# Cache rows made in B's up projection, B's residual in and out over 24 units, h2 of B in the last eleven, B's x asked for piece by piece

## The chip, the cores and the metric

The kernel runs on the 8 cores of one Trainium2 chip. Each core works on its own share, and no core waits for another; they share only the memory behind them. The metric is the device time of the slowest core in microseconds (us). Each core has TensorE (PE in the profile), VectorE (DVE), ScalarE (ACT), GpSimd (POOL) and SyncE (SP), which only issues transfers here. Transfers issued by POOL go through the software queue, those of SP through the hardware queue; both end on the same 16 DMA engines of the core.

## The reference, cut to what matters

One decoder layer, for new sequences and for sampled tokens:

```
h = rms_norm(x, norm_mix_pre);  proj = h @ w_in          # -> gate u, gate v, SSD z, SSD x/B/C, dt
v = layer_norm(gelu(a_v), ln_g, ln_b)                    # rows of the last chunk are an output (chunk_v)
mix = concat([gate_out, ssm_out]) @ w_out
x = x + rms_norm(mix, norm_mix_post)                     # "x1"
h2 = rms_norm(x, norm_ffn_pre)
up = causal_conv3(h2 @ w_up);  g, u = split(up)
f = (gelu(g) * u) @ w_down
y = x + rms_norm(f, norm_ffn_post)
```

D_MODEL is 2048, the feed-forward width 5632. A core has 1024 prompt positions and 128 sampled tokens. The cache rows of the change are `chunk_v`: normalised v times `ln_g` plus `ln_b`.

## The kernel before, in words

Everything is feature-major: 128 features on the partitions, tokens along the row. The tokens of a core are worked in two groups: A (510 outputs) and B (642: 514 prompt positions and 128 sampled). The five engine programs walk through one list of stages, of which the change concerns

- `wA`: output projection of A, 16 units f (L820 to L866), each with one 1 MB slot of `w_out`. Meanwhile ScalarE and VectorE make the norm of B's input `x` (`act_nsq`, `dve_nadd`, `dve_nout`) in three pieces: B,0 and B,1 of 256 tokens, asked for by SP in four transfers each (`sp_x`, L2296), and B,2, the sampled tokens (`xsm`). Piece 0 is squared in units 0 to 3, piece 1 in units 5 to 8, piece 2 in units 10 to 13, and TensorE takes a mean (L401) after units 4, 9 and 14.
- `wB`: output projection of B, 16 units. VectorE makes `h2` of A in it from `x1` read back (`x_A`). SP and POOL make the cache rows: for each of 8 blocks r SP loads three 256 KB pieces into `cvs[r % 2]` (L2393), POOL multiplies and adds (L2224, L2226), SP stores (L2397). POOL does block r in unit 7 + r, just behind the weight load of that unit.
- `uA`, `dA`, `uB`, `dB`: up and down projection of A, then of B. The up projection has 44 units c; unit c of A is 32 matmuls of 512 columns (L885) on one 1 MB slot of `w_up`.

Weights go through a ring of four slots in an order written out once. `pool_load` (L2080) issues the load of slot j when TensorE has finished slot j - 4, and it stands in POOL's program in front of POOL's other work of the same unit. So whatever POOL waits for in unit c delays the load for unit c + 5. At the end of every stage each engine drains and signals (L337 is in these waits).

The residual of B runs inside `uA`: VectorE scales block f of `mo` (`dve_xn`, L1873), POOL adds the input row block `xr` (`pool_x1`, L2134), SP stores the sum to `x_B` (L2409) and loads the block f + 3 into the ring of three `xr` buffers (L2405); ScalarE squares it (`act_sqx`), VectorE accumulates (`dve_accx`). Then comes a mean on TensorE (L867) after unit 25, the root on ScalarE in unit 26, and `dve_h2B` for block c - 28 in units 28 to 43. Block f of the residual is handled in unit 4 + f (VectorE, POOL), 6 + f (ScalarE), 8 + f (accumulation). `h2` of B is first read in `uB`.

`uB` handles the output of A in its units 4 to 19 (`pool_y`, stores `yTa`); after that SP waits for the end of the stage.

Of the kernel before, what the change touches and what calls it, by code (L numbers as in the profile page):

```python
# [98 lines left out]
def emit(nc, tables, strict):  # L99
# [175 lines left out]
    wv = [place(43.0625 + 4 * r, "wv", [128, 1024]) for r in range(4)]  # L275
    cvs = [place(6 * i, "cvs", [128, 3, 512]) for i in range(2)]
    hx = place(162.5, "hx", [128, 16, 3], BF16)
# [592 lines left out]
    CB = 6  # L870

    def pe_up(pe, g):
        h = h2[g]
        for c in range(44):
            W = pe_w(pe)
            for z in range(2):
                for ck, (c0, n, o0, npr, s) in enumerate(UCH[g]):
                    bk = pe_bank(pe, 6, de, "fconv", g, c, z, ck)
                    if c == 0 and z == 0 and ck == 0:
                        pe.wait_ge(dq.h, dq.of("h2", g, 7))  # L880
                    for k in range(16):
                        kk = z * 16 + k
                        if c == 0 and z == 0 and ck == 0 and k >= 8:
                            pe.wait_ge(dq.h, dq.of("h2", g, k))
                        o = pe.matmul(bk[:, 0:n], W[:, kk * 128:(kk + 1) * 128], h[:, k, c0:c0 + n],  # L885
                                      start=(k == 0), stop=(k == 15))
                    o.then_inc(mm.h, mm.ev("up", g, c, z, ck))
            pe_wdone()
            if g == "A" and c == 1:
                pe_chain_mean(pe, "B", "m")  # L890
            if g == "A" and c == 25:
                pe_chain_mean(pe, "B", "x")
            if g == "B" and c == 1:
                pe_chain_mean(pe, "A", "f")
# [459 lines left out]
    def act_up(a, g):  # L1354
        for c in range(44):
            q = c % 2
            if c == 2:
                act_chain_rs(a, *(("B", "m") if g == "A" else ("A", "f")))
            if g == "A" and c == 26:
                act_chain_rs(a, "B", "x")  # L1360
            for z in range(2):
                ch = c + 44 * z
                for ck, (c0, n, o0, npr, s) in enumerate(UCH[g]):
                    w = npr + (128 if s else 0)
                    a.wait_ge(mm.h, mm.of("up", g, c, z, ck))
                    if c >= 2 and ck == 0:
# [6 lines left out]
                         ).then_inc(aq.h, aq.ev("fg", g, c))  # L1373
            if g == "A" and 6 <= c < 22:
                act_sqx(a, "B", c - 6)

    def act_down(a, g):
# [3 lines left out]
        else:  # L1381
            a.wait_ge(y_out.h, y_out.of("A", 15))

        def evac(f, ck):
# [525 lines left out]
    def dve_up(v, g):  # L1910
# [39 lines left out]
        for c in range(44):  # L1950
# [4 lines left out]
            if g == "A":  # L1955
                if 4 <= c < 20:
                    dve_xn(v, "B", c - 4)
                if 8 <= c < 24:
                    dve_accx(v, "B", c - 8)
                if c >= 28:  # L1960
                    dve_h2B(v, c - 28)
            else:
# [254 lines left out]
    def pool_wout(pl, g):  # L2217
        for f in range(16):
            pool_load(pl)
            if g == "B" and 7 <= f < 15:  # L2220
                r = f - 7
                b = cvs[r % 2]
                pl.wait_ge(cv_in[r % 2].h, cv_in[r % 2].of(r))
                pl.tensor_tensor(b[:, 0, :], b[:, 0, :], b[:, 1, :], MUL).then_inc(po.h, po.ev())  # L2224
                pl.wait_ge(po.h, po.n)
                pl.tensor_tensor(b[:, 0, :], b[:, 0, :], b[:, 2, :], ADD).then_inc(po.h, po.ev("cv", r))  # L2226

    def pool_up(pl, g):
        for c in range(44):
            pool_load(pl)  # L2230
            if g == "A" and 4 <= c < 20:
                pool_x1(pl, "B", c - 4)
            if g == "B" and 4 <= c < 20:
                pool_y(pl, "A", c - 4)

    def pool_y(pl, g, f):
# [73 lines left out]
    def sync_prog(s):  # L2310
# [14 lines left out]
        s.wait_ge(sx.h, sx.of("gs", "A", 15))  # L2325
        sp_x(s, "B", 0)
        sp_x(s, "B", 1)
        s.wait_ge(dq.h, dq.of("hT", "B", 0))
# [52 lines left out]
        for f in range(16):  # L2381
            if f >= 4:
                s.wait_ge(dq.h, dq.of("h2", "A", f - 4))
            s.dma_start(out=x1A[f % 4][:, :], in_=x1d["A"][f, :, :]).then_inc(xr_in[f % 4].h, xr_in[f % 4].dma("h2", f))
        s.wait_ge(de.h, de.of("mixg", "B", 15))
        s.wait_ge(cvx_out.h, cvx_out.of("all"))
        for r in range(10):
            if r < 8:
                if r >= 2:
                    s.wait_ge(cv_out[r % 2].h, cv_out[r % 2].of(r - 2))  # L2390
                for x, src in ((0, cvx_d[r // 4, :, (r % 4) * 512:(r % 4 + 1) * 512]), (1, lnrep_d[0, r % 4, :, :]),
                               (2, lnrep_d[1, r % 4, :, :])):
                    s.dma_start(out=cvs[r % 2][:, x, :], in_=src).then_inc(cv_in[r % 2].h, cv_in[r % 2].dma(r))  # L2393
            if 1 <= r <= 8:
                k = r - 1
                s.wait_ge(po.h, po.of("cv", k))
                s.dma_start(out=o_cv["ps"[k // 4]][:, k % 4, :], in_=cvs[k % 2][:, 0, :]  # L2397
                            ).then_inc(cv_out[k % 2].h, cv_out[k % 2].dma(k))

# [13 lines left out]
        for f in range(20):  # L2413
# [5 lines left out]
            if f >= 4:  # L2419
                s.wait_ge(po.h, po.of("y", "A", f - 4))  # L2420
                s.dma_start(out=yT["A"][f - 4, :, :], in_=fo["A"][:, f - 4, :]).then_inc(y_out.h, y_out.dma("A", f - 4))
        s.wait_ge(de.h, de.of("fconv", "B", 43, 1, 1))
        s.dma_start(out=o_fconv_p[:, :, :], in_=hist_f[:, :, :]).then_inc(misc_out.h, misc_out.dma("fconv"))
# [184 lines left out]
```

## Time and profile before

| | |
|---|---|
| runs of the kernel | 2812.86 us median of 3 (2631.25, 2812.86, 2946.97) |
| the profiled execution | 2642.97 us, span 2641.4 us on core 3 |
| spans of the 8 cores in it | 2619.6 to 2641.4 us; cores 1, 3, 4 and 5: 2641.3, 2641.4, 2639.7, 2639.8 |
| granted TensorE clock in it | 0.947 to 0.954 of full |
| PE / DVE / ACT / POOL busy | 88% / 50% / 34% / 25% of the span |
| stage wB / uA / dA / uB / dB on core 3 | about 1366-1532 / 1532-1882 / 1882-2036 / 2036-2424 / 2424-2620 us |

The shares are means over stages with different limits; the stage list tells which rows belong to which work. The profiled execution lies near the fastest of the three runs, and two of the three are far above it.

### The profile page before, as it was taken

To read this page: it belongs to the slowest core of one execution; us is meant where nothing else is said; L and a number is where in the kernel's file an instruction comes from. 1 tells how busy PE (TensorE), PEld (TensorE's weight loads), DVE (VectorE), ACT (ScalarE), POOL (GpSimd) and SP (SyncE) were. 2 spreads that over 40 slices of the span, in tenths; PEclk is the share of its full clock that TensorE was granted. 3 is DMA by queue.
4 is the path that set the end of the run, shared out by engine and by line. 5 is a ranking of instruction groups with operands and counts; after the bars stand their busy time and mean duration, and the time that the engine had idled before them with its cause. 6 is when DMAs were issued, how large, how long until landed. Compare 5 with 4: busy or idle time off the path is not lost.

```text
span 2641.4 us, 44765 instructions; the slowest of 8 cores (2619.6 to 2641.4 us)
## 1 busy us (share of the span) xinstructions
PE 2328.0 (88%) x15905; PEld 1486.6 (56%) x15905; DVE 1319.7 (50%) x2867; ACT 886.4 (34%) x1528; POOL 658.2 (25%) x718
## 2 busy tenths in 40 slices
PE   3887999979978899966679979799999999999996
PEld 1466886557436565543446634344444777776774
DVE  3667434874226826775432126556301787775003
ACT  2655532551215524543212123233211433332111
POOL 0336422540003814533330221200010111000003
PEclk8999998999989999997879989899999999999998
DMA  8676693346975873348976889999889898666964
GB/s 206 123 147 116 111 160 66 65 81 122 194 141 120 187 134 65 65 140 216 237 189 127 188 170 178 190 179 165 169 154 162 143 179 154 117 126 121 204 121 124
DMA packets 86569, 386.71 MB, mean 146 GB/s; under 512 B 9552, under 2 KB 20048, under 8 KB 58448
## 3 DMA queue, kind: packets, MB, share of 16 engines
q0 software_dynamic: 39888, 268.58, 59.6%
q1 hardware_dynamic: 46464, 115.27, 14.2%
q8 instruction: 131, 2.15, 0.3%
q14 instruction: 86, 0.70, 0.1%
HBM read 609.32 MB, written 43.07 MB: 247 GB/s over the span
## 4 chain that ended last, share of the span: by engine, by line
PE 61%; DMA 16%; DVE 9%; issue 6%; ACT 4%; POOL 2%; SPq 1%; POOLq 1%; DVEq 0%; ACTq 0%
PE psum L885 22%; PE psum L909 12%; PE psum L466 7%; PE psum L549 5%; PE psum L832 4%; DMA t_sj<-sstT 4%; DMA t_xr<-xrb 3%; PE psum L596 3%; PE psum L772 2%; DMA t_x1r<-x_A 2%; DMA t_cvs<-lnrep 2%; DMA t_xst<-xsm 2%; DMA o_sst_s<-t_sj 1%; DMA t_xst<-xl 1%; PE psum L926 1%
## 5 line engine op out<-in xcount | busy, mean ns | idle before, releaser
L885 PE MATMUL psum<-t_h,t_wslot 128*128 128x512 bf16 (+2 forms) x4224 | 705.1, 329 | 34.4 <-DMA t_wslot<-w_up 33.6
L885 PEld LDWEIGHTS psum<-t_h,t_wslot 128*128 128x128 bf16 x4224 | 412.0, 98 | 327.7 <-issue 58.6
L1368 ACT ACTIVATE t_fa<-psum,t_cpk 128x510 f32<-128x510 f32 (+2 forms) x264 | 176.5, 670 | 440.8 <-PE psum L885 333.8
L909 PE MATMUL psum<-t_actT,t_wslot 128*128 128x321 bf16 (+1 forms) x1936 | 321.9, 328 | 1.7 <-DVE t_fa L1934 0.9
L832 PE MATMUL psum<-t_mix,t_wslot 128*128 128x321 bf16 (+1 forms) x1536 | 259.5, 332 | 6.5 <-ACT t_accw L1326 3.1
L909 PEld LDWEIGHTS psum<-t_actT,t_wslot 128*128 128x128 bf16 x1936 | 188.4, 97 | 135.2 <-issue 2.5
L1923 DVE SCALAR_TENSOR_TENSOR t_fa<-psum,t_cpk,t_fa 128x510 f32<-128x510 f32 (+2 forms) x264 | 151.0, 572 | 224.1 <-ACT t_fa L1368 224.1
L832 PEld LDWEIGHTS psum<-t_mix,t_wslot 128*128 128x128 bf16 x1536 | 152.0, 99 | 112.5 <-issue 8.6
L1974 DVE TENSOR_TENSOR t_accf<-t_accf,t_sqf 128x510 f32<-128x510 f32 (+2 forms) x32 | 23.2, 726 | 316.8 <-ACT t_sqf L1392 316.8
L2090 POOL TENSOR_TENSOR t_cacc<-t_cacc,t_caccb 128x512 f32<-128x512 f32 (+2 forms) x88 | 116.4, 1323 | 237.9 <-DVE t_caccb L1516 140.2
L2080 POOL DMA_DIRECT2D t_wslot<-w_up x88 | 48.0, 546 | 450.9 <-PE psum L885 419.7
L1934 DVE SCALAR_TENSOR_TENSOR t_fa<-psum,t_cpk,t_fa 128x510 f32<-128x510 f32 (+2 forms) x264 | 150.5, 570 | 18.7 <-DVE t_fa L1923 0.5
L466 PE MATMUL psum<-t_hL,t_wslot 128*128 128x512 bf16 (+2 forms) x960 | 151.8, 317 | 0.0
L1516 DVE SCALAR_TENSOR_TENSOR t_cacc<-psum,t_cpk,t_cacc 128x512 f32<-128x512 f32 (+2 forms) x88 | 65.9, 748 | 147.8 <-ACT t_caccb L1069 109.3
L466 PE MATMUL psum<-t_hB,t_wslot 128*128 128x322 bf16 (+1 forms) x768 | 111.1, 304 | 17.2 <-DVE t_sconv L1534 17.2
L1388 ACT COPY t_fo<-psum 128x321 f32<-128x321 f32 (+1 forms) x48 | 23.0, 479 | 304.5 <-PE psum L909 284.0
L466 PEld LDWEIGHTS psum<-t_hL,t_wslot 128*128 128x128 bf16 x960 | 94.5, 100 | 45.4 <-issue 4.3
L1064 ACT ACTIVATE t_cacc<-psum,t_cpk 128x512 f32<-128x512 f32 (+2 forms) x88 | 70.8, 804 | 138.8 <-PE psum L466 138.8
L2080 POOL DMA_DIRECT2D t_wslot<-w_down x64 | 33.8, 528 | 333.4 <-PE psum L909 274.9
L466 PEld LDWEIGHTS psum<-t_hB,t_wslot 128*128 128x128 bf16 x768 | 74.2, 98 | 54.3 <-issue 23.6
L1847 DVE TENSOR_TENSOR t_accw<-t_accw,t_sqw 128x512 f32<-128x512 f32 (+1 forms) x30 | 24.7, 822 | 142.7 <-ACT t_sqw L1326 142.6
L772 PE MATMUL psum<-t_hB,t_wslot 128*128 128x320 bf16 x512 | 93.9, 346 | 0.0
(305 smaller groups left out, 3549.4 us busy)
## 6 DMA issues: line engine op xcount, KB each, us to landing
t_wslot<-w_up POOLq DMA_DIRECT2D x88, 1024.0 KB, 11.6
t_wslot<-w_in POOLq DMA_DIRECT2D x76, 1024.0 KB, 9.7
t_wslot<-w_down POOLq DMA_DIRECT2D x64, 704.0 KB, 7.5
t_wslot<-w_out POOLq DMA_DIRECT2D x32, 1024.0 KB, 13.7
t_wslot<-w_v POOLq DMA_DIRECT2D x16, 1024.0 KB, 10.0
t_sj<-sstT SPq DMA_DIRECT2D x32, 512.0 KB, 6.2
o_sst_s<-t_sj SPq DMA_DIRECT2D x32, 512.0 KB, 9.1
t_xst<-xl SPq DMA_DIRECT2D x16, 512.0 KB, 14.6
```

What stands on the lines that cost most here:

```text
L466: o = pe.matmul(psf[:, r0:r0 + n], W[:, (half * 16 + k) * 128:(half * 16 + k + 1) * 128], H[g][:, k, c0:c0 + n], start=(k == 0), stop=(k = ...
L549: o = pe.matmul(bk[:, 0:n], W[:, kk * 128:(kk + 1) * 128], H[g][:, k, c0:c0 + n], start=(k == 0), stop=(k == 15))
L596: o = pe.matmul(bk, h[:, k, c0:c0 + 128], W[:, (k % 8) * 512:(k % 8 + 1) * 512], start=(k == 0), stop=(k == 15))
L772: o = pe.matmul(bk[:, 0:n], W[:, kk * 128:(kk + 1) * 128], H[g][:, k, c0:c0 + n], start=(k == 0), stop=(k == 15))
L832: o = pe.matmul(bk[:, 0:n], W[:, k * 128:(k + 1) * 128], mix[g][:, k, c0:c0 + n], start=(i == 0), stop=(i == 31))
L885: o = pe.matmul(bk[:, 0:n], W[:, kk * 128:(kk + 1) * 128], h[:, k, c0:c0 + n], start=(k == 0), stop=(k == 15))
L909: o = pe.matmul(bk[ck][:, 0:n], W[:, k * 128:(k + 1) * 128], actT[g][:, kk, c0:c0 + n], start=(kk == 0), stop=(kk == 43))
L1368: a.activation(fa[q][z][:, o0:o0 + w], pb("fconv", g, c, z, ck)[:, 2:2 + w], AF.Identity, bias=fcw[:, ch, 3:4], scale=fcw[:, ch, 2:3]).the ...
L1923: v.scalar_tensor_tensor(out, bk[:, 1:1 + npr], w(1), out, MUL, ADD).then_inc(dq.h, dq.ev())
L1934: o = v.scalar_tensor_tensor(out, bk[:, 0:npr], w(0), out, MUL, ADD)
L2080: pl.dma_start(out=wslot[j % NSLOT][:, 0:n], in_=din[w][idx, :, :]).then_inc(wload[j % NSLOT].h, wload[j % NSLOT].dma(j))
L2090: pl.tensor_tensor(cacc[u % 3][:, o:npr], cacc[u % 3][:, o:npr], caccb[g][u % 2][:, o:npr], ADD).then_inc(po.h, po.ev("conv", g, c))
```

## The change

1. The making of the cache rows leaves `wB` on POOL and on SP. It is now in `uB`: a function `pool_cv(r)` called in units 24, 26, ... 38, behind the weight load of the unit; the SP part comes after the stores of A's output. The buffers `cvs` move from KB 0 to KB 89 (where A's output lay), so SP first waits for `y_out` of A, and ScalarE at the start of `dB` waits for the last two stores.
2. The residual blocks of B are handled in the units of `X1B`, `{4 + 3*f//2: f}`: 16 blocks in units 4, 5, 7, 8, ... 26 in place of 4 to 19; squares two units later, accumulation four units later. The mean moves from behind unit 25 to behind unit 31, the root from 26 to 32.
3. `h2` of B is made in units 33 to 43, one or two blocks each, in place of one each in 28 to 43.
4. In `wA` SP waits until piece B,0 of x has landed before it asks for B,1.

```diff
-    cvs = [place(6 * i, "cvs", [128, 3, 512]) for i in range(2)]
+    cvs = [place(89 + 6 * i, "cvs", [128, 3, 512]) for i in range(2)]
...
+    X1B = {4 + 3 * f // 2: f for f in range(16)}
...
-            if g == "A" and c == 25:
+            if g == "A" and c == 31:
                 pe_chain_mean(pe, "B", "x")
...
-            if g == "A" and c == 26:
+            if g == "A" and c == 32:
                 act_chain_rs(a, "B", "x")
...
-            if g == "A" and 6 <= c < 22:
-                act_sqx(a, "B", c - 6)
+            if g == "A" and c - 2 in X1B:
+                act_sqx(a, "B", X1B[c - 2])
...
             a.wait_ge(y_out.h, y_out.of("A", 15))
+            for i in range(2):
+                a.wait_ge(cv_out[i].h, cv_out[i].of(6 + i))
...
-                if 4 <= c < 20:
-                    dve_xn(v, "B", c - 4)
-                if 8 <= c < 24:
-                    dve_accx(v, "B", c - 8)
-                if c >= 28:
-                    dve_h2B(v, c - 28)
+                if c in X1B:
+                    dve_xn(v, "B", X1B[c])
+                if c - 4 in X1B:
+                    dve_accx(v, "B", X1B[c - 4])
+                if c >= 33:
+                    for f in range((c - 33) * 16 // 11, (c - 32) * 16 // 11):
+                        dve_h2B(v, f)
...
     def pool_wout(pl, g):
         for f in range(16):
             pool_load(pl)
-            if g == "B" and 7 <= f < 15:
-                r = f - 7
-                b = cvs[r % 2]
-                pl.wait_ge(cv_in[r % 2].h, cv_in[r % 2].of(r))
...
     def pool_up(pl, g):
         for c in range(44):
             pool_load(pl)
-            if g == "A" and 4 <= c < 20:
-                pool_x1(pl, "B", c - 4)
+            if g == "A" and c in X1B:
+                pool_x1(pl, "B", X1B[c])
             if g == "B" and 4 <= c < 20:
                 pool_y(pl, "A", c - 4)
+            if g == "B" and 24 <= c < 40 and c % 2 == 0:
+                pool_cv(pl, c // 2 - 12)
+
+    def pool_cv(pl, r):
+
+        b = cvs[r % 2]
+        pl.wait_ge(cv_in[r % 2].h, cv_in[r % 2].of(r))
+        pl.tensor_tensor(b[:, 0, :], b[:, 0, :], b[:, 1, :], MUL).then_inc(po.h, po.ev())
+        pl.wait_ge(po.h, po.n)
+        pl.tensor_tensor(b[:, 0, :], b[:, 0, :], b[:, 2, :], ADD).then_inc(po.h, po.ev("cv", r))
...
         sp_x(s, "B", 0)
+        for k in range(4):
+            s.wait_ge(x_in[0][k].h, x_in[0][k].of("B", 0))
         sp_x(s, "B", 1)
```

The SP loop of the cache rows (`for r in range(10)`, with its loads, its wait for POOL and its stores) is unchanged in itself; it moves from in front of B's residual loads to behind the stores of `yTa`, and its first wait, for the end of B's gate stage, becomes one for `y_out` of A.

## Rows read from the trace of the kernel before

**Rows 1.** Windows of core 3 by stage (columns as in its first line).

```profile
core 3: us, PE busy (x) PEld busy (x) DVE busy (x) ACT busy (x) POOL busy (x), PEclk, DMA share, GB/s
...
1532.00:1882.00 350.00, 320.76 (x1416) 141.59 (x1416) 193.97 (x264) 110.25 (x158) 52.81 (x65) 0.95 0.96 172
...
2036.00:2424.00 388.00, 387.11 (x2820) 272.30 (x2820) 293.74 (x933) 140.07 (x225) 42.73 (x61) 1.00 0.77 138
```

**Rows 2.** Timeline of PE, core 3, end of wB to dA (start, length, work, idle before).

```profile
1509.42 17.71 PE L832 MATMUL psum<-t_mix,t_wslot 128*128 128x321 bf16 x128 [1.43 <-DMA t_wslot<-w_out]
1532.06 15.77 PE L885 MATMUL psum<-t_h,t_wslot 128*128 128x512 bf16 x64 [4.93 <-DMA t_wslot<-w_up]
1547.66 1.25 PE L867 MATMUL psum<-t_accw,t_c 128*128 128x321 f32 x4
1556.79 16.81 PE L885 MATMUL psum<-t_h,t_wslot 128*128 128x512 bf16 x64 [7.88 <-DMA t_wslot<-w_up]
...
1712.96 43.17 PE L885 MATMUL psum<-t_h,t_wslot 128*128 128x512 bf16 x192 [7.33 <-DMA t_wslot<-w_up]
...
1757.05 124.48 PE L885 MATMUL psum<-t_h,t_wslot 128*128 128x512 bf16 x576
1882.32 152.80 PE L909 MATMUL psum<-t_actT,t_wslot 128*128 128x510 bf16 x704 [0.79 <-issue]
```

**Rows 3.** Who waited for whom, core 3 (us in total, times, longest).

```profile
POOL t_mo L2134 <- DMA t_xr<-xrb: 77.4, 9, 15.4
POOL t_cvs L2224 <- DMA t_cvs<-lnrep: 70.9, 7, 16.3
...
PE psum L885 <- DMA t_wslot<-w_up: 33.6, 9, 7.9
```

**Rows 4.** Timeline of POOL at the border of wB and uA.

```profile
1522.38 0.59 POOL L2080 DMA_DIRECT2D t_wslot<-w_up  x1
...
1553.45 0.59 POOL L2080 DMA_DIRECT2D t_wslot<-w_up  x1
1567.55 1.58 POOL L2080 DMA_DIRECT2D t_wslot<-w_up  x3 [13.51 <-PE psum L885]
```

**Rows 5.** Two more windows of core 3, same columns: residual in uA, late uB.

```profile
1590.00:1725.00 135.00, 117.71 (x516) 51.15 (x515) 80.65 (x108) 42.26 (x62) 32.45 (x32) 0.94 1.00 185
...
2240.00:2400.00 160.00, 160.00 (x1169) 112.73 (x1168) 119.08 (x387) 56.46 (x92) 9.50 (x18) 1.00 0.65 121
```

**Rows 6.** Transfers: issues, KB each, median us from issue to landing.

```profile
t_wslot<-w_up POOLq DMA_DIRECT2D x88, 1024.0 KB, 11.6
...
t_xr<-xrb SPq DMA_DIRECT2D x16, 321.0 KB, 20.0
x_B<-t_mo SPq DMA_DIRECT2D x16, 321.0 KB, 29.7
...
t_cvs<-lnrep SPq DMA_DIRECT2D x16, 256.0 KB, 9.9
```

**Rows 7.** Landing of w_up: issued at 1580-1730, 1780-1850, 2220-2400 us.

```profile
DMA to landing us min/median/max: 13.2/18.9/27.5
...
DMA to landing us min/median/max: 8.5/9.8/13.3
...
DMA to landing us min/median/max: 6.5/8.5/9.6
```

**Rows 8.** SP queue: its wait after A's output, until the end of uB.

```profile
SPq L2422 <- DVE t_fcv L1941: 208.2, 1, 208.2
```

**Rows 9.** wA: x of B, issued 656.0-658.1, then 658.1-660.1; ACT; PE.

```profile
DMA to landing us min/median/max: 9.7/11.4/13.4
...
DMA to landing us min/median/max: 13.4/25.2/42.2
...
701.33 1.06 ACT L992 ACTIVATE t_nq<-t_xst 128x1024 f32<-128x1024 f32 x1
...
777.09 2.04 PE L401 MATMUL psum<-t_nq,t_c 128*128 128x128 f32 x8 [12.58 <-DVE t_nq L1465]
```

More of the change, by code:

```diff
@@ L2219, in pool_wout @@
             pool_load(pl)
-            if g == "B" and 7 <= f < 15:
-                r = f - 7
-                b = cvs[r % 2]
-                pl.wait_ge(cv_in[r % 2].h, cv_in[r % 2].of(r))
-                pl.tensor_tensor(b[:, 0, :], b[:, 0, :], b[:, 1, :], MUL).then_inc(po.h, po.ev())
-                pl.wait_ge(po.h, po.n)
-                pl.tensor_tensor(b[:, 0, :], b[:, 0, :], b[:, 2, :], ADD).then_inc(po.h, po.ev("cv", r))
     def pool_up(pl, g):
@@ L2384, in sync_prog @@
             s.dma_start(out=x1A[f % 4][:, :], in_=x1d["A"][f, :, :]).then_inc(xr_in[f % 4].h, xr_in[f % 4].dma("h2", f))
[L2385 to L2398, printed above, removed]
         s.wait_ge(dq.h, dq.of("h2", "A", 15))
@@ L2421, in sync_prog @@
                 s.dma_start(out=yT["A"][f - 4, :, :], in_=fo["A"][:, f - 4, :]).then_inc(y_out.h, y_out.dma("A", f - 4))
+        s.wait_ge(y_out.h, y_out.of("A", 15))
+        s.wait_ge(cvx_out.h, cvx_out.of("all"))
+        for r in range(10):
+            if r < 8:
+                if r >= 2:
+                    s.wait_ge(cv_out[r % 2].h, cv_out[r % 2].of(r - 2))
+                for x, src in ((0, cvx_d[r // 4, :, (r % 4) * 512:(r % 4 + 1) * 512]), (1, lnrep_d[0, r % 4, :, :]),
+                               (2, lnrep_d[1, r % 4, :, :])):
+                    s.dma_start(out=cvs[r % 2][:, x, :], in_=src).then_inc(cv_in[r % 2].h, cv_in[r % 2].dma(r))
+            if 1 <= r <= 8:
+                k = r - 1
+                s.wait_ge(po.h, po.of("cv", k))
+                s.dma_start(out=o_cv["ps"[k // 4]][:, k % 4, :], in_=cvs[k % 2][:, 0, :]
+                            ).then_inc(cv_out[k % 2].h, cv_out[k % 2].dma(k))
         s.wait_ge(de.h, de.of("fconv", "B", 43, 1, 1))
```

## The prediction

> **What bounds the kernel now.** I read the stage windows first [rows 1]. In uB TensorE is busy 387.11 of 388 us at granted clock 1.00 (the 2.4 GHz level), so work can be put beside it for nothing as long as nothing stops it. In uA it is busy 320.76 of 350 us at clock 0.95 while the DMA engines are busy 0.96 of the time: that stage is near the limit of its transfers, and there something can be won. Then the timeline of PE [rows 2]: units without a gap run at 124.48 us for 576 matmuls, 18 units, 6.92 us a unit. 44 units and two means of 1.25 us would be 306.8 us. From 1532.06 to 1881.5 us (the first matmul of dA less its 0.79) uA took 349.5, so 42.7 us too much. In front of it stand 4.93 us without weights, and 1.43 in the last units of wB. **49.0 us** is all that can be won here. The list of waits [rows 3] splits it: 33.6 us in nine waits of uA for w_up, with the 1.43 it is 35.0 us idle. The other 14.0 us are matmuls at a lower clock behind the gaps (64 of them in 15.77 and 16.81 us in place of 13.83) [rows 2]: 0.4 us for every idle us.
>
> Two causes stand in POOL's program, in front of weight loads. It waited 70.9 us for the pieces of the cache rows and 77.4 us for blocks of the residual [rows 3]. The loads of the first four slots of uA were issued from 1522.38 to 1553.45 us [rows 4], the last of them 26 us after w_out's last unit had freed its slot at 1527.1 us (1509.42 + 17.71, [rows 2]). The next load came at 1567.55 us only. The row names TensorE as its releaser, but unit 0 of uA was over by about 1540 us; what lies between is the end of the stage on POOL, its drain. That is a wait which the change leaves in.
>
> **Part 1, cache rows out of wB.** It removes from POOL's queue eight waits (70.9 us) and 16 operations, and the loads of w_up in front of uA go out when the slots come free. The drain then follows the last load at about 1526 us. Taken at the 13.51 us of [rows 4] it holds back the load of unit 4 until 1540 us; landing 10 us later it is there at 1550, and TensorE wants it four units and a mean after 1526, at 1555. So both big gaps before 1577 (4.93 and 7.88 us) and the one of 1.43 go. On the SP queue B's first three residual blocks, now behind the cache rows, are asked for as soon as h2 of A is made, in wB.
>
> In uB the same work costs nothing on the path by my sum. Cover: TensorE needs 8.8 us a unit (388/44), a lone weight load lands in 8.5 us [rows 7] against three units of lead, 26.4 us, so POOL may be 17.9 us late. Its two operations stand behind the load of the unit and take about 1 us each (42.73 us for 61 entries in uB, 44 of them issues of 0.59 us [rows 1, 4]). The transfers are 8 x 4 x 0.262 MB = 8.4 MB [rows 6] in 16 units, 141 us, or 60 GB/s on top of 121 GB/s at a share of 0.65 [rows 5]; 121/0.65 is 186, so it fits with 5 GB/s to spare, and even a full queue only uses lead. SP has 208.2 us there in which it only waits [rows 8]; the last block is made in unit 38, some 50 us before the end of uB, so ScalarE's new wait in front of dB is met long before. If the cover failed, the first rival below has the price. The wait of SP for the stores of A's output holds up only the cache rows themselves.
>
> **Part 2, the residual over 24 units.** No byte is saved; what changes is when they move. While it runs today the engines are full: share 1.00 at 185 GB/s [rows 5]. The new demand over 24 units is 24 x 1.049 MB of weights, 25.2 MB, and 29 pieces of 0.329 MB [rows 6] (13 loads, as three are already in, and 16 stores), 9.5 MB. 34.7 MB at 185 GB/s are 187.6 us, while TensorE wants to be through in 24 x 6.92 = 166.0 us. 21.6 us are missing. What can be eaten is the lead of the ring: three units, 20.8 us, less the 9.8 us in which a load lands when there is no residual [rows 7] leaves 10.9 us. **10.7 us of gaps remain**, late in units 4 to 26. Some of them will be too short to lower the clock: I take 2 us of slower matmuls between 0 and 0.4 x 10.7 = 4.3. Sum 12.7 us. Bounds: with the stage's own mean rate, 172 GB/s at share 0.96 [rows 1], which is 179 GB/s, the demand is 194 us, the gaps 17 us and with 0.4 for each 24 us; if the whole lead could be eaten, 1 us.
>
> POOL's wait for residual blocks is the other side of it. A block is asked for when the one three before it is done; this lead grows from 3 units (20.8 us) to 4.5 units (31.1 us), against a median landing of 20.0 us [rows 6]. Most of the 77.4 us should go; the weight loads behind them are then late by the transfer alone.
>
> **Parts 3 and h2.** The mean behind unit 31 needs the accumulation of unit 30, the root in unit 32 comes before the first h2 in unit 33: one unit of margin each, 6.9 us, against single operations on three engines. VectorE is busy 193.97 of 350 us in uA with 264 operations, 0.73 us each [rows 1]; in the last eleven units it gets five blocks more, some 4 us on 76. What is pushed behind is the last product of unit 43, by one block; dA reads it after 43 matmuls of 0.217 us (152.80/704, [rows 2]), 9 us into the stage. Zero, between 0 and 1 us.
>
> **Part 4, x of B in pieces.** The first four transfers landed in 9.7 to 13.4 us, the next, queued behind them, in 13.4 to 42.2 [rows 9]. Asked for at about 670 us in place of 660 and landing within 42.2, piece B,1 is in by 712 us. ScalarE squares its first part at 701.33 us, so it waits 11 us at worst, less than the three units that TensorE has in free banks. The late one in this stage is B,2, for which TensorE stood 12.58 us [rows 9]; its request hangs on piece B,0's output, which the change leaves alone, in engines equally full of weights. Zero, between -12.6 (that gap gone too) and +12.6 (one like it for B,1). Here the Trainium skill speaks against the change: "DMA: Bandwidth & Descriptors", Rules for kernel authors, says to issue a transfer early and wait late. By that rule the later request is the loss, the fourth rival; the trace shows early requests landing slowly because they queue among each other.
>
> **The sum.** 49.0 - 12.7 = 36.3 us, 2642.97 - 36.3 = **2606.7 us**; gains of 25 to 49 by the bounds of part 2. Four cores have spans within 2 us of the longest; I take it that they lose to the same waits, so that the slowest core gains as the shown one does. The profiled execution is 12 us above the fastest of the three runs; their median, 2812.86, is from far longer executions and I set the sum against the profiled one. Two executions can differ by these 12 us, and a difference under 2% (53 us) is about what a measurement of this kernel can't tell from none.
>
> **Rivals.**
> 1. *The hole moves to uB (slower).* POOL again waits for pieces of the cache rows in front of weight loads. It decides from 17.9 us of lateness on. With the 70.9 us of today [rows 3] piled up, 53 us would be idle and 21 of clock lost: 2607 + 74 = 2681. Against it: share 0.65, and SP has two units for each block. Chance 0.04.
> 2. *The residual still stops POOL.* Landing under full engines takes over 31 us, POOL stands in pool_x1, and the gaps after 1577 stay: 33.6 - 4.9 - 7.9 = 20.8 idle, 29 us with clock, gain 20, 2623. For it: x_B has a median of 29.7 us [rows 6], and the engines stay full. Chance 0.14.
> 3. *All of it goes.* The residual needs less than I count, since blocks and stores fill what the weights leave in wB and behind unit 26. Gain 48, 2595. For it: today's rate contains POOL's standstills. Chance 0.20.
> 4. *B,1 late in wA.* 12.6 us more, 2619. Chance 0.05.
> 5. *B,2 earlier.* With fewer transfers queued at the start of wA the 12.58 us go as well: 2594, or 2582 together with rival 3. Chance 0.06.
>
> That the change doesn't do what it says is weak: the calls are gone from wB and only their first wait differs. My forecast keeps 0.51.
>
> **Range.** Forecast 2594 to 2618 by its bounds, rivals 2, 3 and 4 within 2595 to 2623; with the 12 us between executions 2582 to 2634. Rival 1 and tails stay out. Faster by over 2% (below 2590) needs rival 5, or rival 3 in a good execution: 0.15. Slower by over 2% is a large form of rival 1: 0.02. Within 2%: 0.83.
>
> **What would show it.** In uA: first matmul within 1 us of wB's last; waits for w_up of 5 to 17 us in total, between units 10 and 26; clock above 0.97; stage 310 to 330 us. POOL waits for xr below 30 us. In uB no wait of TensorE for weights, share 0.9 and more where the cache rows are made. In wA the gap before the last mean as before. I am wrong if uA keeps gaps of 5 us that follow a wait of POOL, or if one appears in uB.

## The result, and the profile after

| | changed kernel | kernel before |
|---|---|---|
| median of 9 runs each | 2616.37 us (2603.72 to 2810.7) | 2687.65 us (2631.25 to 2946.97) |
| ratio of comparable executions | 0.9895, 95% interval 0.9867 to 0.9923 | 1 |
| the profiled execution | 2605.16 us, span 2603.6 us on core 1 | 2642.97 us, span 2641.4 us on core 3 |

Both kernels have executions that are some per cent longer on every core of a die; the ratios leave them out, while the medians hold them, above all that of before. The gain is 1.05% of the kernel before, about 28 us. Between the two profiled executions it is 37.8 us.

Windows of the changed kernel, core 1: uA, its middle, uB, and the part of uB with the cache rows (columns as in [rows 1]):

```profile
1524.00:1844.00 320.00, 309.75 (x1416) 139.16 (x1416) 191.45 (x264) 110.10 (x159) 48.37 (x60) 0.99 0.97 172
1560.00:1710.00 150.00, 140.12 (x643) 62.37 (x642) 92.31 (x127) 50.88 (x75) 33.09 (x35) 0.99 1.02 186
1998.00:2386.00 388.00, 387.04 (x2818) 272.25 (x2818) 303.86 (x932) 140.21 (x226) 63.63 (x77) 1.00 0.85 160
2209.00:2334.00 125.00, 125.00 (x914) 88.07 (x912) 101.64 (x299) 44.69 (x72) 26.21 (x29) 1.00 0.86 172
```

Against [rows 1] uA is 30 us shorter, with TensorE at clock 0.99 in place of 0.95 and the DMA share at 0.97 in place of 0.96. The middle of the stage, [rows 5], moves the same 186 GB/s at a full share, but TensorE is busy 140 of 150 us there where it was 118 of 135. uB is as long as before: the cache rows raise its share from 0.77 to 0.85, and TensorE does not stop. The timeline of PE on core 1, from wB to uB:

```profile
1523.97 13.97 PE L887 MATMUL psum<-t_h,t_wslot 128*128 128x512 bf16 x64 [0.68 <-issue]
1537.78 1.25 PE L867 MATMUL psum<-t_accw,t_c 128*128 128x321 f32 x4
1538.86 124.61 PE L887 MATMUL psum<-t_h,t_wslot 128*128 128x512 bf16 x576
1663.68 7.07 PE L887 MATMUL psum<-t_h,t_wslot 128*128 128x512 bf16 x32 [0.21 <-DMA t_wslot<-w_up]
1672.02 7.07 PE L887 MATMUL psum<-t_h,t_wslot 128*128 128x512 bf16 x32 [1.27 <-DMA t_wslot<-w_up]
...
1708.68 50.99 PE L887 MATMUL psum<-t_h,t_wslot 128*128 128x512 bf16 x224 [6.43 <-DMA t_wslot<-w_up]
1759.51 1.25 PE L867 MATMUL psum<-t_accw,t_c 128*128 128x321 f32 x4
1760.59 83.04 PE L887 MATMUL psum<-t_h,t_wslot 128*128 128x512 bf16 x384
1844.42 152.96 PE L911 MATMUL psum<-t_actT,t_wslot 128*128 128x510 bf16 x704 [0.79 <-issue]
...
2016.57 368.64 PE L887 MATMUL psum<-t_h,t_wslot 128*128 128x322 bf16 x2688
```

Where [rows 2] have 4.93 and 7.88 us there is now an unbroken run of 20 units. What is left are six gaps late in the residual's stretch, 9.9 us in all: five of 1.3 us at most (the fence leaves out three) and one of 6.43. The 64 matmuls after the border take 13.97 us, not 15.77: the clock had not fallen. From 1523.97 to 1843.63 us (the first matmul of dA less its 0.79) uA takes 319.7 us. The waits of the same core, and POOL at the border:

```profile
POOL t_mo L2139 <- DMA t_xr<-xrb: 32.8, 5, 12.2
PE psum L887 <- DMA t_wslot<-w_up: 9.9, 6, 6.4
```

```profile
1523.83 0.53 POOL L2085 DMA_DIRECT2D t_wslot<-w_up  x1 [8.25 <-PE psum L832]
1534.62 0.53 POOL L2085 DMA_DIRECT2D t_wslot<-w_up  x1 [10.26 <-PE psum L887]
```

These answer to [rows 3] and [rows 4]. POOL's 70.9 us for pieces of the cache rows have no successor on any core; its 77.4 us for residual blocks are 32.8 here (32.8 to 80.1 over the eight cores). The last of the first four slots is asked for at 1523.83 instead of 1553.45 us. The next load goes out at 1534.62, after POOL's drain, some 4 us after unit 0 has freed its slot (1523.97 + 6.99); this costs TensorE nothing.

The one large gap, 6.43 us at 1708.68 in front of unit 25, follows a wait of POOL:

```profile
1693.19 1.31 POOL L2139 TENSOR_TENSOR t_mo<-t_mo,t_xr 128x642 f32<-128x642 f32 x1 [12.21 <-DMA t_xr<-xrb]
1694.46 1.10 POOL L2085 DMA_DIRECT2D t_wslot<-w_up  x2
```

The first of these two loads is that of unit 25. Its slot was free at 1679.1 us (1672.02 + 7.07), so it went out 15.4 us late, and it landed 14.0 us later. A gap of 5 us and more in these units, 24 to 28, stands on four of the eight cores. Whether POOL's wait is its cause is the question of the experiments below.

The gap ahead of the last mean in wA, [rows 9], is still there on this core:

```profile
775.90 2.05 PE L401 MATMUL psum<-t_nq,t_c 128*128 128x128 f32 x8 [10.96 <-DVE t_nq L1469]
```

**One core or eight.** The stages were also read on all eight cores of each profiled execution. In us, means of the eight: the gap ahead of the last mean in wA; wB, from its first matmul to that of uA; uA, to the first matmul of dA; TensorE's idle time within it, the border included, without the gaps that end no wait (0.7 us). Counting only the rows that name w_up gives up to 1.2 us less.

| kernel | gap in wA | wB | uA | idle in uA |
|---|---|---|---|---|
| before | 5.6 | 162.1 | 347.1 | 33.0 |
| changed | 1.4 | 156.4 | 321.5 | 11.2 |
| changed, again (e5) | 12.3 | 156.5 | 326.1 | 14.0 |
| changed, third (e12) | 1.6 | 156.8 | 322.0 | 10.6 |

wB and uA together fall from 509.2 to 477.9, 482.6 and 478.8 us, 27 to 31 us. The gap in wA stands on four of eight cores before, then on one, on eight and on two (one of them 0.5 us): it comes and goes with the execution.

### The profile page after: what moved, and what is told of

The parts are those of the page before. It is cut to its first block, busy times and chain, and to the rows that moved or that the text cites. A ratio compares the mean times of both kernels' runs of the same rounds, so it can differ in the third digit from the quotient of the medians.

```text
span 2603.6 us, 44771 instructions; the slowest of 8 cores (2583.2 to 2603.6 us)
## 1 busy us (share of the span) xinstructions
PE 2321.8 (89%) x15905; PEld 1485.9 (57%) x15905; DVE 1323.9 (51%) x2867; ACT 887.1 (34%) x1528; POOL 659.0 (25%) x718
## 4 chain that ended last, share of the span: by engine, by line
PE 68%; DMA 11%; DVE 9%; issue 6%; ACT 3%; POOL 2%; POOLq 1%; SPq 0%; DVEq 0%; ACTq 0%
PE psum L887 23%; PE psum L911 12%; PE psum L832 9%; PE psum L466 7%; PE psum L549 5%; PE psum L596 3%; DMA t_sj<-sstT 3%; DMA t_xr<-xrb 3%; PE psum L772 2%; DMA o_sst_s<-t_sj 1%; DMA t_xst<-xsm 1%; DVE t_caccb L1520 1%; PE psum L928 1%; DMA t_xst<-xl 1%; DVE t_mix L1722 1%
## 5 line engine op out<-in xcount | busy, mean ns | idle before, releaser
L887 PE MATMUL psum<-t_h,t_wslot 128*128 128x512 bf16 (+2 forms) x4224 | 694.3, 326 | 11.3 <-DMA t_wslot<-w_up 9.9
L911 PE MATMUL psum<-t_actT,t_wslot 128*128 128x321 bf16 (+1 forms) x1936 | 322.0, 328 | 1.7 <-DVE t_fa L1938 0.9
L466 PEld LDWEIGHTS psum<-t_hL,t_wslot 128*128 128x128 bf16 x960 | 94.4, 100 | 45.1 <-issue 3.5
L1066 ACT ACTIVATE t_cacc<-psum,t_cpk 128x512 f32<-128x512 f32 (+2 forms) x88 | 70.9, 806 | 139.0 <-PE psum L466 139.0
L2085 POOL DMA_DIRECT2D t_wslot<-w_down x64 | 33.8, 528 | 333.5 <-PE psum L911 275.1
## 6 DMA issues: line engine op xcount, KB each, us to landing
t_wslot<-w_out POOLq DMA_DIRECT2D x32, 1024.0 KB, 12.8
```

What stands on the lines that cost most here:

```text
L466: o = pe.matmul(psf[:, r0:r0 + n], W[:, (half * 16 + k) * 128:(half * 16 + k + 1) * 128], H[g][:, k, c0:c0 + n], start=(k == 0), stop=(k = ...
L911: o = pe.matmul(bk[ck][:, 0:n], W[:, k * 128:(k + 1) * 128], actT[g][:, kk, c0:c0 + n], start=(kk == 0), stop=(kk == 43))
L2085: pl.dma_start(out=wslot[j % NSLOT][:, 0:n], in_=din[w][idx, :, :]).then_inc(wload[j % NSLOT].h, wload[j % NSLOT].dma(j))
```

## The experiments

All ran with eight cores, beside the kernel before on the same chip, in four sessions. "Mean core" is the mean of the eight core times over the comparable executions, "slowest" the mean of their slowest core; differences are to the kernel before of the same session.

| kernel | ratio and interval | slowest | mean core | gap in wA | wB | uA | idle in uA |
|---|---|---|---|---|---|---|---|
| e1 without part 4 | 0.9845 (0.9809-0.9881) | -39.4 | -33.8 | 8.4 | 156.6 | 323.1 | 11.8 |
| e2 part 1 alone | 0.9873 (0.9846-0.9900) | -32.0 | -26.6 | 9.2 | 156.7 | 328.8 | 15.5 |
| e3 parts 2, 3 alone | 0.9968 (0.9937-0.9999) | -8.2 | -7.0 | 7.1 | 162.9 | 344.4 | 31.1 |
| e4 changed + B,2 early | 0.9829 (0.9799-0.9860) | -45.1 | -36.5 | 0.0 | 156.6 | 323.5 | 12.7 |
| e5 changed | 0.9865 (0.9829-0.9901) | -35.1 | -33.3 | 12.3 | 156.5 | 326.1 | 14.0 |
| e6 no residual stored (leaves it out of B's output) | 0.9778 (0.9736-0.9820) | -59.5 | -51.8 | 3.7 | 156.3 | 306.9 | 0.0 |
| e7 over 27 units | 0.9846 (0.9815-0.9877) | -40.2 | -36.8 | 8.2 | 156.6 | 320.9 | 11.3 |
| e8 part 4 alone | 0.9999 (0.9974-1.0025) | -0.3 | +0.1 | 11.4 | 163.4 | 351.9 | 37.4 |
| e9 e4 + e7 | 0.9839 (0.9804-0.9874) | -42.4 | -34.0 | 0.0 | 156.8 | 322.0 | 11.2 |
| e10 four xr buffers | 0.9896 (0.9858-0.9933) | -27.7 | -26.4 | 4.2 | 156.9 | 323.8 | 12.3 |
| e11 rows in 8 units | 0.9905 (0.9874-0.9936) | -25.1 | -24.6 | 7.2 | 156.8 | 323.2 | 11.3 |
| e12 changed | 0.9843 (0.9802-0.9884) | -39.5 | -32.7 | 1.6 | 156.8 | 322.0 | 10.6 |
| e13 = e9 | 0.9802 (0.9763-0.9841) | -50.2 | -38.5 | 0.0 | 157.1 | 319.9 | 10.0 |
| e14 e9 + e10 | 0.9793 (0.9761-0.9825) | -52.6 | -40.7 | 0.0 | 156.7 | 318.8 | 9.5 |

**The parts one by one (e1, e2, e3, e8).** e2 has the cache rows in uB and everything else as before: the old units for the residual (`X1B = {4 + f: f for f in range(16)}`, the mean after unit 25, `h2` in units 28 to 43) and x asked for together; e3 keeps the cache rows in wB and has the new `X1B`; e1 and e8 differ from the changed kernel and from the kernel before in one place:

```diff
         sp_x(s, "B", 0)
-        for k in range(4):
-            s.wait_ge(x_in[0][k].h, x_in[0][k].of("B", 0))
         sp_x(s, "B", 1)
```

> The changed kernel with B,0 and B,1 of x asked for together again, as before. My sum gives the piecewise request zero: same time as the changed kernel (2616 us), waits of TensorE for w_up in uA 10 us as there, and in wA the same kind of gap before the last mean (12 to 16 us on some cores, none on others). Rival (issue early, wait late): the piecewise request costs up to 12.6 us, and this kernel is then faster than the changed one by that, 2604. Rival (fewer queued transfers help): it is slower by up to 12 us, 2628.

> Only part 1: the cache rows are made in uB; residual in units 4 to 19, mean behind unit 25, h2 in units 28 to 43 and x of B asked for together, as before. My sum: the gaps in front of units 0, 2 and 4 go (16 us idle of 35, with the clock 22). The residual now wants 16 x 1.049 + 9.5 = 26.3 MB in 16 units, 142 us at 185 GB/s against 110.7, so 31.5 missing less 10.9 of lead is 20.6 us of gaps, 27 with clock: uA at 334 us, gain 22 us, about 2630. Rival (the bytes are the same, spreading is worth nothing): uA at 320 us as in the changed kernel, time as there.

> Only parts 2 and 3: the residual over units 4 to 26 and h2 in 33 to 43; the cache rows stay in wB. My sum: the gaps in front of units 0, 2 and 4 stay (4.9, 7.9 and 3.5 us, 22 us with clock), POOL waits about 70 us for the cache rows; the later ones shrink to 10.7 us or less: gain 12 us, 2640 x 0.995 = 2628 to 2632. Rival (cache rows were only a detail): gain as in the changed kernel, uA at 320 us. Rival (spreading is nothing): time of the kernel before, gaps after unit 8 of 15 to 20 us.

> The kernel before with part 4 only: piece B,1 of x asked for when B,0 has landed. My sum says zero, ratio 1.000. But in the profiled executions the gap before the last mean of wA stood on 5 of 8 cores in each kernel that asks for both together and on 1 of 8 in the changed kernel. If the piecewise request does that, the gap is on at most 2 cores here, the mean over cores falls by 3 to 6 us and the slowest core by up to 10: ratio 0.996 to 0.999.

Part 1 is most of the change: 26.6 us of the mean core alone, while parts 2 and 3 alone give 7.0; both together 33.8, about their sum. Neither size was as expected: 22 us for e2 with uA at 334 us (found 328.8), and 12 for e3. Part 4 is nothing: 0.9999 alone. The changed kernel of e5 and e12 lies within the interval of e1, which leaves part 4 out; the first comparison, 0.9895, lies just outside it. In e8 the gap in wA stands on all cores but one, where at most two were expected (that expectation also counts five cores in the kernel before; there are four). Core 3 of e8 and core 0 of e5:

```profile
784.83 2.05 PE L401 MATMUL psum<-t_nq,t_c 128*128 128x128 f32 x8 [19.57 <-DVE t_nq L1465]
```

```profile
784.77 2.05 PE L401 MATMUL psum<-t_nq,t_c 128*128 128x128 f32 x8 [17.82 <-DVE t_nq L1469]
```

So it would be wrong to read the small gap of the first profile after (one core of eight) as a gain of part 4. The waits of e3, core 0, fit the small gain of spreading alone: POOL still waits for cache rows ahead of the weight loads, uA begins with its loads late, and the idle time is cut into 19 gaps in place of nine, with much the same sum.

```profile
POOL t_cvs L2227 <- DMA t_cvs<-lnrep: 74.2, 7, 18.0
POOL t_mo L2137 <- DMA t_xr<-xrb: 61.2, 7, 15.9
PE psum L887 <- DMA t_wslot<-w_up: 35.3, 19, 7.3
```

**What limits uA: bytes or POOL (e6, e7, e10, e13, e14).** Each is an edit of the changed kernel.

```diff
# e6: no store of x_B; the output of B adds the plain input row
-                s.dma_start(out=x1d["B"][f - 3, :, :], in_=mo["B"][:, f - 3, :]).then_inc(x1_out.h, x1_out.dma("B", f - 3))
...
-            s.dma_start(out=FI["B"]["x1"][f][:, :], in_=x1d["B"][f, :, :]).then_inc(x1b_in.h, x1b_in.dma("all"))
+            s.dma_start(out=FI["B"]["x1"][f][:, :], in_=xres["B"][f, :, :]).then_inc(x1b_in.h, x1b_in.dma("all"))
# e7: 27 units; the mean after unit 34 and h2, two blocks a unit in 36 to 43, not shown
-    X1B = {4 + 3 * f // 2: f for f in range(16)}
+    X1B = {4 + 5 * f // 3: f for f in range(16)}
# e10: a fourth buffer for the residual rows; SP then loads block f + 4, not shown
-                "xr": [place(139.75 + 2.5625 * i, "xr", [128, 642]) for i in range(3)]}}
+                "xr": [place(at, "xr", [128, 642]) for at in (139.75, 142.3125, 144.875, 20.5)]}}
```

> The changed kernel without the 16 stores of B's x1 (5.3 MB) in the up projection of A; at the end the plain input x of B is added in place of x1, so y of B lacks the first residual. This halves what the residual moves. If the gaps of 10 us late in uA are the lack of transfer rate (34.7 MB at 185 GB/s, 187.6 us, against 166 and 10.9 of lead), the demand is now 29.5 MB, 159 us: no gap at all in uA, stage at 307 to 308 us, gain of about 12 us on every core. Rival (landing times and POOL's standstill in the residual make them, not the bytes): gaps of 5 us and more remain.

> The changed kernel with the residual over 27 units (block f in unit 4 + 5f//3, to unit 29), the mean behind unit 34, h2 in units 36 to 43, two blocks each. Demand 28.3 + 9.5 = 37.8 MB, 204.5 us, against 186.7: 17.8 missing less 10.9 of lead is 6.9 us of gaps in place of 10.7; 4 to 5 us faster than the changed kernel. Rival: VectorE with two blocks of h2 in each of the last eight units is late with the products, and dA or the last units of uA show new gaps: same or slower.

> Changed kernel with four buffers for the residual rows of B on their way through the up projection of A instead of three; bytes and order unchanged. Theory of the transfer rate: the bytes asked for in that stage are the limit, so POOL waits less for the residual rows (below 15 us on the core shown) while TensorE's gaps in the stage stay at 12 to 16 us and the time stays within 3 us of the changed kernel. Rival: POOL, standing still at a residual block, issues the next weight loads late, and this makes the gaps; then they fall by half, to 6 to 8 us, and the time by 6 to 8 us.

Without the stores uA has its ideal length on every core, 306.9 us in the mean (306.8 was counted from [rows 2]). The mean core is 18.5 us below that of e5 on the same chip, where about 12 were expected; uA alone is 19.2 us shorter. Timeline of PE and a window of core 7 of e6:

```profile
1534.19 13.97 PE L887 MATMUL psum<-t_h,t_wslot 128*128 128x512 bf16 x64 [0.68 <-issue]
1548.00 1.25 PE L867 MATMUL psum<-t_accw,t_c 128*128 128x321 f32 x4
1549.09 207.36 PE L887 MATMUL psum<-t_h,t_wslot 128*128 128x512 bf16 x960
1756.28 1.25 PE L867 MATMUL psum<-t_accw,t_c 128*128 128x321 f32 x4
1757.37 83.04 PE L887 MATMUL psum<-t_h,t_wslot 128*128 128x512 bf16 x384
```

```profile
1560.00:1700.00 140.00, 140.00 (x651) 63.44 (x649) 89.94 (x124) 49.60 (x73) 31.25 (x33) 1.00 1.01 180
```

The engines are as full as before, but TensorE loses nothing: 180 GB/s is about what it and the loads of the residual ask for. So a share of 1.00 by itself does not show a loss. e6 alone does not part the two theories, as POOL no longer waits for a residual block on any core there. e7 moves the same bytes over three units more: 3.5 us less than e5 in the mean core (4 to 5 were forecast), idle 11.3 instead of 14.0; the intervals of the two overlap. e10, whose session has no changed kernel to compare with, shows only half of what it was to show: POOL's waits for residual rows fell to 39 us in the mean of eight cores, from 47.8 in the changed kernel's first profile and 58.5 in e5, not below 15. e14, with both edits and B,2 early, did it. Its expectation and that of its partner:

> The kernel of e9_early_and_27 beside the changed kernel itself on the same chip. Theory: the gap in the output projection of A falls on some cores in each execution, so a core that has it is mostly the slowest; without it the mean of the cores falls by the mean gap, 4 to 8 us, and 2 to 3.5 us more by the spread over 27 units, and the slowest core by more than the mean core: 10 to 14 us against 6 to 10. Rival: the slowest core is set by later stages alone; then slowest and mean core fall alike.

> e13 plus the fourth buffer for residual rows. By the transfer-rate theory the gaps in the up projection of A are set by bytes, so the time stays within 3 us of e13; if POOL's standstills still count, it falls by 3 to 6 us.

Core 3 of e13, then core 2 of e14, the core of e14 where POOL waited longest (five cores have no such wait):

```profile
POOL t_mo L2140 <- DMA t_xr<-xrb: 47.8, 5, 13.2
...
PE psum L888 <- DMA t_wslot<-w_up: 10.4, 14, 1.5
```

```profile
POOL t_mo L2140 <- DMA t_xr<-xrb: 10.7, 3, 3.9
...
PE psum L888 <- DMA t_wslot<-w_up: 10.5, 12, 2.4
```

A window of each over the same stretch, then the loads of units 22 to 32 of core 2 of e14:

```profile
1560.00:1720.00 160.00, 154.90 (x712) 68.80 (x711) 98.41 (x136) 55.14 (x81) 31.04 (x35) 1.00 1.01 184
```

```profile
1560.00:1720.00 160.00, 155.17 (x714) 68.91 (x711) 99.11 (x137) 54.30 (x80) 32.38 (x36) 1.00 1.01 183
```

```profile
DMA to landing us min/median/max: 21.6/22.3/23.7
```

POOL's wait goes from 45 to 3 us in the mean of the cores, TensorE's idle time from 10.0 to 9.5. In the kernel with 27 units POOL's wait for the residual is a symptom of the full engines, not what sets the sum of the gaps. These loads all go out within 0.6 us of their slot's release and take 22 us to land, where the late load of unit 25 above took 14.0: what POOL's wait takes from a load, the shorter landing largely gives back. POOL's wait shapes single gaps (6.4 us in the changed kernel, 2.4 at most in e14) but moves their sum little. For the 24 units of the changed kernel itself this was tested in part only, by e10.

**The cover in uB (e11).**

```diff
-            if g == "B" and 24 <= c < 40 and c % 2 == 0:
-                pool_cv(pl, c // 2 - 12)
+            if g == "B" and 24 <= c < 32:
+                pool_cv(pl, c - 24)
```

> Changed kernel with the cache rows of B made in eight successive units (24 to 31) of the up projection of B instead of in every second one; bytes unchanged. Sum as for the lead in the prediction: 8.4 MB of rows and 8 units of 1.05 MB of weights are 16.8 MB, at 186 GB/s 90 us, against some 70 us that the units take including what TensorE does beside; 20 us are missing against a lead of 17.9 us measured before that stage, so a gap of 0 to 4 us and a time within 5 us of the changed kernel. Rival, the hole moved to the up projection of B: the stores and weight loads hold each other up, and TensorE waits 15 us or more there. If neither, the stage has more room than the sum gives it, and the time does not move.

Core 3 of e11 loses most, 2.04 + 4.35 = 6.4 us in uB; three cores wait for no weights there, the mean is 2.3 (0 to 4 was the forecast). Its PE timeline, a window of the dense stretch, and POOL's wait:

```profile
2302.03 17.71 PE L887 MATMUL psum<-t_h,t_wslot 128*128 128x322 bf16 x128 [2.04 <-DMA t_wslot<-w_up]
2324.09 72.03 PE L887 MATMUL psum<-t_h,t_wslot 128*128 128x322 bf16 x512 [4.35 <-DMA t_wslot<-w_up]
```

```profile
2210.00:2300.00 90.00, 90.00 (x657) 63.17 (x655) 73.93 (x216) 31.71 (x51) 22.70 (x23) 1.00 0.89 170
```

```profile
POOL t_cvs L2240 <- DMA t_cvs<-lnrep: 55.0, 6, 16.0
```

POOL stands for 55 us in front of weight loads and TensorE loses 6 of them: the lead of three units covers the rest. The first rival of the prediction, its 70.9 us piled up, does not come about even with the rows made twice as densely.

**The gap in wA (e4, e9), and what the slowest core gains (e5, e12).** e4 gives B,2 a buffer of its own, so SP need not wait until B,0's output is made:

```diff
+    xsm2 = place(154.5, "xsm2", [128, 16, 128])
...
-    XT = {("B", 0): xstB[0], ("B", 1): xstB[1], ("B", 2): xstB[0]}
+    XT = {("B", 0): xstB[0], ("B", 1): xstB[1], ("B", 2): xsm2}
...
-        s.wait_ge(dq.h, dq.of("hT", "B", 0))
+        s.wait_ge(de.h, de.of("mixg", "A", 15))
```

> The changed kernel, and the sampled tokens of x (piece B,2) get an 8 KB buffer of their own and are asked for behind piece B,1 at the start of wA, not when piece B,0 has been used. If the slowest core is the one that stood for this piece (12.6 and 19.1 us on cores 3 and 1 before, 0 to 6.6 on the others), the gap in front of the last mean of wA vanishes on all cores and the time falls by 5 to 15 us against the changed kernel, to 2601 to 2611. Rival: the cores lose the time again in the gate stage of B, which waits for the states' transfers, or the earlier transfer stops w_out: no change, 2616.

> The changed kernel itself, on the chip of these runs, as the measure for the others. By the mean of the eight cores' spans its profiled execution lies 37 us below that of the kernel before (2595 against 2632), as summed; its ratio over executions was 0.9895 only. If that ratio is low because the slowest of eight cores is drawn anew in each execution, the mean over cores will again be 36 to 40 us lower and the ratio between 0.983 and 0.990. Rival: the piecewise request of x costs something in some executions, then it comes out above the kernel with x asked for together (0.9845).

> Changed kernel with two more edits together: B,2's rows get a buffer of their own and are asked for right behind B,1's (as in e4_xsm_early), and the residual and the last mean lie over 27 units with h2 in units 36 to 43 (as in e7_spread_27). If the gap ahead of the up projection of A and the gaps inside the up projection of A are separate costs, the two add: 7 to 8 us from the first (mean gap over the cores in e1 and e5) less what was seen, and 3.5 us from the second, so 6 to 10 us below the changed kernel in the mean of the cores, a ratio to the kernel before of 0.981 to 0.984, no gap ahead of the last mean on any core, and 318 to 322 us in the up projection of A. Rival: what the one gives back is lost in a later stage, where the next transfer is late; then the mean of the cores stays within 3 us of the changed kernel.

> The changed kernel itself, once more beside the kernel before on one chip. Stage sums of the profiles so far (up projection of A and the stage ahead of it, mean of eight cores: 509.2 us before, 477.9 and 482.6 after) put the gain of the mean core at 27 to 32 us, ratio 0.988 to 0.990; the sum of the prediction, if it held for the slowest core of every execution, would give 36.3 us, 0.986.

The gap is gone on all eight cores of e4, e9, e13 and e14, and the cores draw together: their spans lie 10.9 to 13.5 us apart in these four profiles and 20.3 to 48.5 in the twelve others. On core 0 of e4 the same mean has no idle time ahead of it:

```profile
760.07 1.05 PE L402 MATMUL psum<-t_nq,t_c 128*128 128x128 f32 x8
```

The gain is smaller than the gap. e4 lies 5.7 us below e1 of the same chip in the slowest core and only 2.7 in the mean core, though the mean gap of e1's profile is 8.4. Some of it is lost again late: from the first matmul of dA to the end of a core pass 761.3 us in the mean of e1's profile and 766.2 in that of e4, most of the difference after the last matmul (21.5 and 25.0 us). Whether the edit does this is not shown, as the other kernels, with the gap or without, lie anywhere from 759.9 to 767.9. e9 missed its forecast for the mean core: 34.0 us below the kernel before, not 6 to 10 beyond the changed kernel's 33, though the changed kernel did not run on that chip.

Two comparisons of the changed kernel give its mean core 32.7 and 33.3 us (e12, e5; 27 to 32 and 36 to 40 were expected), all three its slowest core 28, 35.1 and 39.5. The three intervals overlap. On one chip e13 lies 5.8 us below the changed kernel of e12 in the mean core and 10.7 in the slowest (2605.4 against 2616.1 us), e14 8.0 and 13.1, and every comparable execution of either is shorter than the shortest of e12. Taking away a gap that falls on some cores only was worth more to the slowest of eight than to the mean, as from e1 to e4. e14 is the fastest kernel that computes everything, ratio 0.9793, and beside e12, the changed kernel on the same chip, 2603.0 against 2616.1 us.

## Why the prediction came out as it did

**The step that failed** is the last of the sum: where it starts, and whose gain it is. The 2812.86 us of the runs shown were set aside ("I set the sum against the profiled one"), and the 36.3 us were taken off the profiled 2642.97 alone. Read as a change of the time that stood for the kernel before, 2606.7 is -7.3%; measured is -1.05% (interval -1.33% to -0.77%). Against the profiled execution it is -1.37%, ratio 0.9863, just outside that interval. With it goes "I take it that they lose to the same waits, so that the slowest core gains as the shown one does".

The runs showed two things in its place. The core shown lost more than most in that execution: wB and uA took 513.5 us on core 3 and 509.2 in the mean of the cores (514.4 on core 5), so 4.3 of the 36.3 us were its own. And the slowest core of eight is another one each time: in the four profiles of the two kernels the cores differ by 20 to 37 us, through the gap in wA (0 to 20 us on a core), the stretch between wA and wB (up to 15 us before) and what follows the last matmul (19.9 to 29.2 us before), none of which the change touches. So one gain of the mean core, about 33 us, gave 28, 35.1 and 39.5 us on the slowest; the first comparison was the lowest of three. How much of these 12 us is chip and how much chance was not separated, and two of the three would not contradict the 36.3.

**The terms inside the sum** were off too, and their errors offset each other: about 20 us for part 1 and 16 for part 2 were counted, 26.6 and 7 were found in the mean core (e2, e3). That 36.3 lies so near the 33 of the mean core is in this respect luck.

**Part 1** went as described (first gap 0.68 us, both big gaps before 1577 and the 1.43 gone, nothing lost in uB) but is worth more than its terms: (4.93 + 7.88 + 1.43) x 1.4 = 20 us were counted, 24 came in wB and uA and 26.6 in the mean core (e2). A likely reason is that the late loads had also emptied the ring ahead of the residual, so that part 1 gives back a full lead at the start of that stretch; no run tested this by itself.

**Part 2** was counted at the other 16 us and is worth 7 in the mean core (7.0 in e3 alone, 7.2 from e2 to e1). The level was right: 10.7 us of gaps and 2 of slower matmuls forecast, 9.9 and 3.0 on core 1, 319.5 us of stage forecast and 319.7 found; on the other cores and in the other profiles uA is up to 10 us longer, and some of the gaps fall behind unit 26. Its basis, a rate of 185 GB/s with the share at 1.00, held in the row at 186, and the gap went to zero when the stores went (e6). But the term has the wrong slope. By the same count the gaps are 20.6 us over 16 units, 10.7 over 24 and 6.9 over 27; the means found are 15.5 (e2), 10.6 to 14.0 (the changed kernel) and 9.5 to 11.3 (e14, e13, e9, e7). So the hit at 24 units is in part luck. What the sum had wrong is one price, 185 GB/s, for every byte. The queues of core 1 of the changed kernel, 1560 to 1710 us (packets, MB, share of the 16 engines), POOL's with the weights first, then SP's with the rows:

```profile
q0 software_dynamic: 2722, 19.81, 83.7%
q1 hardware_dynamic: 3455, 7.91, 17.5%
```

A MB of weights took the engines 6.3 us (0.837 x 150 / 19.81), a MB of rows 3.3 (0.175 x 150 / 7.91). Over 1560 to 1700 us it is 6.1 to 6.3 and 3.2 to 3.6 on all 24 cores of the changed kernel, e13 and e14.

Spreading adds units with their weights, and these alone already fill 6.55 of 6.92 us; that is why it buys so little. An estimate with 6.25 and 3.4 us a MB in the prediction's own count (a unit 6.55 us, the rows 32.4) gives 15.7 us of gaps over 16 units, 12.8 over 24, 11.7 over 27, and none without the stores: close to what was found in all four. It is worked out from the traces and was not tested by a run of its own. The weights are float32 in memory and are written as bf16, and the MB are those written; whether the conversion or the queue makes them dear was not separated. The Trainium skill, "DMA: Bandwidth & Descriptors", Issuing engines are not separate DMA queues, says that transfers started by different engines run on the same 16 DMA engines and interleave. The trace agrees: the residual goes through SP's queue and the weights through POOL's, and without SP's stores TensorE's 14.0 us of gaps for weights are 0.0 (e5, e6).

"Most of the 77.4 us should go", "below 30 us", was too hopeful: 32.8 us on core 1, 48 in the mean of the eight (77 before). And the prediction's own sign of being wrong, gaps of 5 us in uA that follow a wait of POOL, did show: 6.43 us on core 1 behind 12.21 us of POOL, with the like on three more cores. Read as a cause it would have misled: rival 2 was priced by POOL's standstills, and e14 shows that these can vanish for half a microsecond of TensorE. The gaps of rival 2, 20.8 us, did not come. Rival 3 (all of it goes) is out too, as the gaps stayed in all profiles that move the bytes.

**Uncovered costs at zero.** uB: no TensorE wait, as forecast; the share there is 0.86, not "0.9 and more", and 172 GB/s, not the 181 of my sum. The same single price is why: rows at 3.4 us a MB and 52 GB/s add 0.18 to the 0.65, not the 0.32 of 60 GB/s in 186. The lead of 17.9 us was tested by e11: with the rows twice as dense TensorE lost 2.3 us in the mean, 6.4 at most. dA takes 154.3 us in the mean core, 154.0 before: part 3 costs nothing that shows. **Part 4** is zero, as forecast, and rivals 4 and 5 did not occur: the gap in wA stands where it did, 10.96 us on core 1 in place of 12.58 on core 3. The Trainium skill, "DMA: Bandwidth & Descriptors", Rules for kernel authors, says to issue a transfer early and wait late. For B,1 the later request cost nothing (0.9999). For B,2 the runs agree with the page: asked for early, with a buffer to land in, its gap of up to 20 us is gone on all cores (e4).

## What to carry to other kernels

Before a gain read on one core is promised for the slowest of many, read the stage on all of them: the core shown is the slowest of one execution, and the time that is reported is another core's the next time. Say also which time the sum starts from, when the runs and the profiled execution differ by 6%. Where the transfers' share is 1.00, count bytes over the stretch and the lead at its start, with a price for each queue, and test the count at a second length before you trust its slope; waits of the issuing engine in that stretch can follow from the full engines and be worth almost nothing (e14), while waits ahead of it were worth more than the gaps they made (e2). And an early request took away its gap here where it got a buffer of its own to land in (e4).

## What the runs showed of the hardware

- The DMA engines carried 180 to 186 GB/s of this mix (weights through POOL's queue, rows through SP's) at a share of 1.00 to 1.02, in five kernels. The two do not cost the same: 6.1 to 6.3 us of the engines for a MB of weights as written, 3.2 to 3.6 for a MB of rows.
- A row block of the residual took up to 43.8 us to land beside a full stream of weights (core 1 of the changed kernel). POOL's longest single wait for one was 10 to 16 us on every core of the kernels with three buffers, whether the total was 32 or 95 us.
- Beside the residual a 1 MB weight load took 21.6 to 23.7 us to land when each went out as its slot came free (e14, units 22 to 32), and 14.0 us when it was 15.4 us late (changed kernel, unit 25).
- At the border of wB and uA POOL's next load came 10.26 us after an issue, 13.51 before ([rows 4]). On all sixteen cores of the two profiles it went out 1.4 to 1.5 us after the load issued ahead of the drain had landed, as if the drain waited for that landing; with the slots already asked for it cost nothing.
- The same kernel on the same eight cores of one chip has core times up to 37 us apart in one execution (2595.5 and 2632.1 us in e5).
